# Zero rows stored two chunks apart, output weights split by halves, the mixer's first tile read back within the projection

## The diff under test

The two halves of the zeros are issued behind the stores of chunks 1 and 2 (counted from 0) instead of behind chunk 5. The first tile of `proj` is put into SBUF within `project`, at the place of the second ring buffer of weights, which has been split by then: seven chunks' columns by a load once chunk 6 is stored, the last chunk's by a copy out of PSUM on ScalarE. `mix_prompt` takes it from there. Of its gate pieces one is now done ahead of the tile, the others at its steps 1, 2 and 4, and the mLSTM scores of the first tile come ahead of the attention scores. In `route` the first tile's weights are split in sixteen blocks, first all of the left 512 columns and then the right ones, and its `merged` tile in two parts.

```diff
 def project
+        tile0 = S["first_proj_tile"]
...
+                    if n == NCH - 1 and t == 0:
+                        eng.wait_ge(w_lo_ready[1], NCH // 2)
+                        copy(tile0[:, 0:CW], banks[b][:, :CW]).then_inc(tile0_copied, 1)
+                        eng.wait_ge(tile0_copied, 1)
...
+                spare = a["expert_rows"][(NE - 1) * SLOTS:MAXB * SLOTS, :].rearrange("(b s) d -> s b d", s=SLOTS)
+                sp.wait_ge(zeros_ready, 1)
                 for n in range(NCH - 2):
                     sp.wait_ge(w_lo_ready[n % 2], n // 2 + 1)
                     load(n + 2)
                     store(n)
-                spare = a["expert_rows"][(NE - 1) * SLOTS:MAXB * SLOTS, :].rearrange("(b s) d -> s b d", s=SLOTS)
-                sp.wait_ge(zeros_ready, 1)
-                for i in range(2):
-                    sp.dma_start(spare[:, :, i * D // 2:(i + 1) * D // 2], bc(zeros[:], 1, MAXB - NE + 1)).then_inc(spare_filled, 16)
+                    if n in (1, 2):
+                        half = slice((n - 1) * D // 2, n * D // 2)
+                        sp.dma_start(spare[:, :, half], bc(zeros[:], 1, MAXB - NE + 1)).then_inc(spare_filled, 16)
...
                 store(NCH - 2)
+                sp.wait_ge(w_lo_ready[1], NCH // 2)
+                sp.wait_ge(stored[0], 32 * (NCH // 2))
+                sp.wait_ge(stored[1], 32 * (NCH // 2 - 1))
+                sp.dma_start(tile0[:, CW:CTOK], a["proj"][0:P, CW:CTOK]).then_inc(tile0_loaded, 16)
                 store(NCH - 1)
+                sp.wait_ge(tile0_loaded, 16)
 def mix_prompt
-        FIRST_STEPS = {1: 4, 4: 5}
+        FIRST_STEPS = {1: 3, 2: 4, 4: 5}
...
-                for u in range(2):
-                    load_tile(u, u)
-                for u in range(2):
-                    load_c_rows(u, u)
+                sp.sem_inc(pt_loaded[0], 16)
+                load_c_rows(0, 0)
+                load_tile(1, 1)
+                load_c_rows(1, 1)
...
                 def head(t, u, tt):
+                    act.wait_ge(pt_loaded[u], 16 * tt + 16)
+                    act.activation(sq[:], pt[u][:, 0:CV], ACT.Square, scale=DH ** -0.5).then_inc(s["sq_ready"], 1)
                     if at(t, 0):
                         for n in range(3):
                             take(0, *PIECES[n])
-                    act.wait_ge(pt_loaded[u], 16 * tt + 16)
-                    act.activation(sq[:], pt[u][:, 0:CV], ACT.Square, scale=DH ** -0.5).then_inc(s["sq_ready"], 1)
-                    if at(t, 0):
-                        take(0, *PIECES[3])
...
-                for n in range(FIRST_PIECES, 4):
+                for n in range(FIRST_PIECES, 3):
                     give(0, *PIECES[n])
...
+                    if at(t, 0):
+                        state_scores()
                     pe.wait_ge(s["qT_ready"], t + 1)
...
+                    if not at(t, 0):
+                        state_scores()
 def route
+    FIRST_K = (slice(0, 2), slice(2, KD))
...
-        stationary(0)
+        def w_out_hi(half, k):
+            cols = slice(512 * half, 512 * half + 512)
+            act.wait_ge(R.w_out_loaded[k], 16)
+            act.copy(w_hi[:, k, cols], w_out[:, k, cols]).then_inc(s["w_hi_ready"], 1)
+        for ks in FIRST_K:
+            act.copy(m_hi[0][:, ks, :], merged(0, P)[:, ks, :]).then_inc(s["first_hi_ready"], 1)
+            if ks.start == 0:
+                w_out_hi(0, 0)
+        for k in range(1, KD):
+            w_out_hi(0, k)
         for k in range(KD):
-            act.wait_ge(R.w_out_loaded[k], 16)
-            act.copy(w_hi[:, k, :], w_out[:, k, :]).then_inc(s["w_hi_ready"], 1)
+            w_out_hi(1, k)
         stationary(1)
...
```

More of the change, by code:

```diff
@@ L154, in project @@
         wg_hi_ready, wg_lo_ready = sem("pj_wg_hi_ready"), sem("pj_wg_lo_ready")
+        tile0_loaded, tile0_copied = sem("pj_tile0_loaded"), sem("pj_tile0_copied")
         w_view = a["w_in"][0].rearrange("(k p) c -> p k c", p=P)
@@ L597, in place @@
             return nc.alloc_sbuf_tensor_at(name, shape, F32, offset=used - 4 * int(np.prod(shape[1:])))
-        pt = [place(f"proj_tile{u}", [P, CTOK]) for u in range(2)]
+        used += 4 * CTOK
+        pt = [S["first_proj_tile"], place("proj_tile1", [P, CTOK])]
         w0_raw, w0_lo, w0_hi = (S["w_proj0"][n] for n in ("raw", "lo", "hi"))
@@ L962, in tile, with state_scores @@
                         finish(t - 1)
+                    def state_scores():
+                        pe.wait_ge(s["mqT_ready"], t + 1)
+                        pe.wait_ge(s["mkT_ready"], t + 1)
+                        pe.wait_ge(s["hT_done"], t + 1)
+                        for h in range(H):
+                            ins = pe.matmul(XC[:, h * P:(h + 1) * P], mkT[:, h, :], mqT[:, h, :], start=True, stop=True)
+                        ins.then_inc(s["st_full"], 1)
+                    if at(t, 0):
+                        state_scores()
                     pe.wait_ge(s["qT_ready"], t + 1)
                     pe.wait_ge(s["kT_ready"], t + 1)
-                    pe.wait_ge(s["mqT_ready"], t + 1)
-                    pe.wait_ge(s["mkT_ready"], t + 1)
                     for g in range(G):
@@ L1657, in route @@
         xt_full xhT_ready lg_full ng_ready gexp_ready dm_ready d_exp_ready tile_done ranks_full s_hot_ready
-        pair_done counts_full home_full home_ready idx_ready consts xn_stored""".split()
+        first_hi_ready first_lo_ready pair_done counts_full home_full home_ready idx_ready consts xn_stored""".split()
     s = {n: sem("r_" + n) for n in names}
@@ L1808, in stationary @@
             r = tile_rows(t)
-            dve.wait_ge(s["m_hi_ready"], t + 1)
+            dve.wait_ge(s["m_hi_ready"], t)
             dve.tensor_tensor(m_lo[t % 2][:, :, 0:r], merged(t, r), m_hi[t % 2][:, :, 0:r].bitcast(F32), ALU.subtract).then_inc(s["m_ready"], 1)
@@ L1874, in step, with w_out_lo @@
             turned(t, u, r)
-        stationary(0)
+        def w_out_lo(half, k):
+            cols = slice(512 * half, 512 * half + 512)
+            dve.wait_ge(s["w_hi_ready"], KD * half + k + 1)
+            dve.tensor_tensor(w_lo[:, k, cols], w_out[:, k, cols], w_hi[:, k, cols].bitcast(F32), ALU.subtract).then_inc(s["w_lo_ready"], 1)
+        for i, ks in enumerate(FIRST_K):
+            dve.wait_ge(s["first_hi_ready"], i + 1)
+            dve.tensor_tensor(m_lo[0][:, ks, :], merged(0, P)[:, ks, :], m_hi[0][:, ks, :].bitcast(F32), ALU.subtract).then_inc(s["m_ready" if i else "first_lo_ready"], 1)
+            if i == 0:
+                w_out_lo(0, 0)
+        for k in range(1, KD):
+            w_out_lo(0, k)
         for k in range(KD):
-            dve.wait_ge(s["w_hi_ready"], k + 1)
-            dve.tensor_tensor(w_lo[:, k, :], w_out[:, k, :], w_hi[:, k, :].bitcast(F32), ALU.subtract).then_inc(s["w_lo_ready"], 1)
+            w_out_lo(1, k)
         stationary(1)
@@ L1979, in product @@
         def product(t, u, r, half):
-            if half == 0:
+            first = isinstance(t, int) and t == 0
+            if half == 0 and not first:
                 pe.wait_ge(s["m_ready"], t + 1)
@@ L1983, in product @@
             for k in range(KD):
-                if half == 0 and isinstance(t, int) and t == 0:
-                    pe.wait_ge(s["w_lo_ready"], k + 1)
+                if first:
+                    if half == 0:
+                        pe.wait_ge(s["first_lo_ready" if k < FIRST_K[0].stop else "m_ready"], 1)
+                    pe.wait_ge(s["w_lo_ready"], KD * half + k + 1)
                 hi, lo = m_hi[u][:, k, 0:r], m_lo[u][:, k, 0:r]
@@ L2568, in build @@
             S["w_proj0"][n] = nc.alloc_sbuf_tensor_at(f"w_proj0_{n}", [P, KD, P], dt, offset=S["room_at"] + 4 * KD * P * i)
+        S["first_proj_tile"] = nc.alloc_sbuf_tensor_at("first_proj_tile", [P, CTOK], F32, offset=S["room_at"])
         R.merged0 = nc.alloc_sbuf_tensor_at("merged0", [P, 5, KD, P], F32, offset=S["room_at"] + 16 * D)
```

## What the kernel has to compute

```python
xn = rmsnorm(x, p["attn_norm_w"])
proj = xn @ p["w_in"]
q, k, v, mq, mk, mv, mo, mi, mf, ga, gb = jnp.split(proj, points, axis=-1)
q = rmsnorm(q.reshape(...), p["q_norm_w"]) * (HEAD_DIM ** -0.5)
k = rmsnorm(k.reshape(...), p["k_norm_w"])
attn = banded_window_attention(q, k, v, p["attn_sinks"])
h, C, n, m = mlstm_chunkwise(mq, mk, mv, i_pre, f_pre, C0, n0, m0)
h = rmsnorm(h, p["mlstm_norm_w"]) * sigmoid(mo)
merged = sigmoid(ga) * (attn @ p["w_proj_attn"]) + sigmoid(gb) * (h @ p["w_proj_mlstm"])
x = x + merged @ p["w_out"]
xn2 = rmsnorm(x, p["ffn_norm_w"])
y = x + hier_moe(xn2, ...)        # group top-1, expert top-2, SwiGLU experts
```

## Where the time went without the edit

| what | before |
|---|---|
| median of 3 runs | 1568.7 us |
| the profiled execution, time and span | 1570.53 us, 1568.8 us |
| TensorE, VectorE, ScalarE, GpSimd busy | 92%, 63%, 46%, 14% of the span |
| longest wait of TensorE for a bank copied out in `project`, 60 to 312 us | 5.2 us |
| granted clock at 280 to 290 us | 0.73 |
| granted clock at 350 to 360 us | 0.50 |
| granted clock at 780 to 785 us | 0.50 |
| DMA moved at 240 to 260 us | 307 to 330 GB/s |

### Its profile

How to read it: one execution, slowest core, us unless ns; L and a number is a source line. 1 busy time by engine, 2 the same in 40 slices (tenths; PEclk the granted TensorE clock), 3 DMA queues, 4 the chain that set the end, 5 groups by cost and what they waited for, 6 DMA issues and landing times.

```text
span 1568.8 us, 21988 instructions
## 1 busy us (share of the span) xinstructions
PE 1449.2 (92%) x8245; PEld 1238.8 (79%) x8245; DVE 994.4 (63%) x1335; ACT 726.8 (46%) x861; POOL 221.7 (14%) x245
## 2 busy tenths in 40 slices
PE   5999999879999999799899969999999999999990
PEld 5999999879999999789778846677777777777760
DVE  4522321135555665667556678888888888888874
ACT  6421121134444444332222117677777777777750
POOL 2600000011111110200110022021111121111123
PEclk8999999988999999899999969999999999999995
DMA  6222228242333321467651159999999999999947
GB/s 227 77 77 77 76 76 264 80 159 70 105 111 105 103 92 56 131 186 236 199 233 60 41 211 372 343 381 391 389 393 384 399 391 398 387 391 398 377 147 278
DMA packets 135751, 347.97 MB, mean 222 GB/s; under 512 B 13529, under 2 KB 91805, under 8 KB 110017
## 3 DMA queue, kind: packets, MB, share of 16 engines
q1 hardware_dynamic: 125416, 312.50, 55.1%
q0 software_dynamic: 6160, 21.89, 4.6%
q10 hardware_dynamic: 4120, 12.85, 2.1%
HBM read 292.91 MB, written 55.28 MB: 222 GB/s over the span
## 4 chain that ended last, share of the span: by engine, by line
PE 41%; DVE 5%; DMA 2%; POOL 1%; issue 1%; ACT 1%; DVEq 0%; POOLq 0%; ACTq 0%
PE xt_ey L2448 3%; PE xt_ey L2447 3%; PE xt_ey L2449 3%; PE y_h_up L2426 3%; PE y_h_up L2425 3%; PE y_h_up L2427 3%; DVE e_w_lo L2318 2%; PE logits_gate L2425 2%; PE logits_gate L2427 2%; PE logits_gate L2426 2%; PE ranks_gate L2425 2%; PE ranks_gate L2427 2%; PE ranks_gate L2426 2%; PE y_x L2414 2%; PE y_x L1987 1%; PE y_x L1988 1%
## 5 line engine op out<-in xcount | busy, mean ns | idle before, releaser
L2318 DVE TENSOR_TENSOR e_w_lo<-mixed,e_w_hi 128x2048 fp32r<-128x2048 f32 x64 | 145.5, 2292 | 5.6 <-ACT e_w_hi L2252 4.1
L2318 DVE TENSOR_TENSOR e_w_lo<-w_out,e_w_hi 128x2048 fp32r<-128x2048 f32 x64 | 143.6, 2283 | 2.1 <-ACT e_w_hi L2252 2.1
L928 PE MATMUL gate_banks<-f_hi,wg_hi 128*128 128x360 f32 (+1 forms) x368 | 124.4, 338 | 1.9 <-PEq L98 1.5
L2252 ACT CAST e_w_hi<-mixed 128x2048 fp32r<-128x2048 f32 x62 | 116.9, 1910 | 15.9 <-ACT e_y_rows L2273 8.9
L2252 ACT CAST e_w_hi<-w_out 128x2048 fp32r<-128x2048 f32 x64 | 121.7, 1904 | 0.7 <-ACT e_y_rows L2273 0.7
L929 PE MATMUL gate_banks<-f_lo,wg_hi 128*128 128x360 f32 (+1 forms) x368 | 121.0, 329 | 0.0
L930 PE MATMUL gate_banks<-f_hi,wg_lo 128*128 128x360 f32 (+1 forms) x368 | 120.9, 329 | 0.0
L2176 POOL CAST idx<-token_of_slot 96x1 uint32 (+1 forms) x31 | 51.3, 1656 | 415.2 <-PE y_x L2414 390.5
L2447 PE MATMUL xt_ey<-e_w_hi,e_hT_hi 128*96 128x512 f32 x256 | 104.0, 406 | 1.4 <-DVE e_hT_lo L2327 1.4
L2448 PE MATMUL xt_ey<-e_w_lo,e_hT_hi 128*96 128x512 f32 x256 | 102.5, 400 | 0.0
L2449 PE MATMUL xt_ey<-e_w_hi,e_hT_lo 128*96 128x512 f32 x256 | 101.4, 396 | 0.0
(11 more groups left out here) (598 smaller groups left out, 3692.3 us busy)
## 6 DMA issues: line engine op xcount, KB each, us to landing
w_out<-in_w_down_e SPq DMA_DIRECT2D x64, 1024.0 KB, 8.8
mixed<-in_w_gate_e SPq DMA_DIRECT2D x32, 1024.0 KB, 7.8
mixed<-in_w_up_e SPq DMA_DIRECT2D x32, 1024.0 KB, 9.2
w_gate<-in_w_gate_e SPq DMA_DIRECT2D x32, 1024.0 KB, 7.4
w_up<-in_w_up_e SPq DMA_DIRECT2D x32, 1024.0 KB
expert_rows<-e_y_rows ACTq DMA_DIRECT2D x32, 384.0 KB, 7.5
proj<-mixed SPq DMA_DIRECT2D x8, 1408.0 KB, 6.1
proj_tile<-proj SPq DMA_DIRECT2D x8, 1408.0 KB, 6.2
```

The lines of the kernel that those rows point to most:

```text
L928: pe.matmul(bank, wg_hi[j][:, k, :], hi, start=(k == 0), stop=False)
L2252: act.copy(hi(i, step, j), raw(i, u, j)).then_inc(hi_ready[i], 1)
L2318: dve.tensor_tensor(lo(i, u, j), raw(i, u, j), hi(i, step, j).bitcast(F32), ALU.subtract).then_inc(lo_ready[i], 1)
```

## Expected

TensorE was taken to bound the kernel nearly everywhere (92% busy), so its idle and half-clock stretches count. The terms 7 + 11 + 4 = 22 us gave 1547 us, range 1538 to 1556.

## On the chip

The edit saved 1.7% of the run time.

The changed kernel takes 1541.52 us (median of 4 runs, 1540.2 to 1542.69) against 1568.55 us before in the same measurement (1568.2 to 1568.99): a ratio of 0.9832, 95% interval 0.9815 to 0.9848, or 27.0 us less. The profiled execution has a span of 1540.9 us, 27.9 us less than before.

A forecast was written before the change was run, and what follows sets the result against it.

The forecast's parts named there:

- 7 us in the projection: End of the projection: zeros issued ahead of the gate weights; moving them gains 5.2 plus some 2 of clock, about 7 us.
- 11 in the mixer's first tile: Mixer's first tile: squares some 6 us earlier, a gate piece fills the second wait, clock may hold; about 11 us.
- 4 at the start of the routing: Start of the routing: with the weights split by halves, tile 1 starts about 4 us earlier.
- the three places: Projection, mixer's first tile and routing, where TensorE stands idle or runs at half clock: 7 + 11 + 4 us.
- what was said to hold TensorE up in the first two: Projection: 5.2 us idle, zeros delaying gate weights; mixer: 2.8 us for normed keys, 3.2 us for the softmax.
- start some 6 us earlier: Mixer's first tile: with the tile already there, the squares start near 320.5 us instead of 326.4.
- 4 to 6 us more come back: Mixer's first tile: gain if the clock then holds, beyond the probabilities' transposes coming about 7 us earlier.
- The feared collision: Strongest way to slower: zeros delay weight loads, TensorE waits 15 us or more in two chunks, about 1580 us; slower 0.02.
- some 35 us: Projection, after the second and third stores: each half of zeros has about 35 us before the next split, needs about 15.
- paces TensorE: Start of the routing: VectorE's eight low halves, 9.3 us, pace TensorE, which starts at 782.8 and still owes the second half.
- proceed together: Start of the routing: split by halves, VectorE and TensorE advance together and tile 1 starts about 4 us earlier.
- The gains reached the end: Experts: paced by TensorE and transfers that start later in program order, so the 22 us should reach the end.

## Review

### Why the prediction was right in its total, and where its steps were off

The forecast was 1547 us, range 1538 to 1556, made of 7 us in the projection, 11 in the mixer's first tile and 4 at the start of the routing; measured were 1541.5 us, 27.0 less than before. The direction and the three places were right, and so was what was said to hold TensorE up in the first two. The mixer's term was too small (11 us against 15.6), and the routing's too large (4 against 2.3), with a wrong step behind it. That the three places come to 23.8 us against a forecast of 22 is in part luck, as these errors go opposite ways, and the other 4.1 us between the traces have no cause that was shown.

- **Main cause: the mixer's first tile.** The first tile of the mixer went from 48.5 to 32.9 us, 15.6 of the 27.9 us between the two traces. It was to start some 6 us earlier, as its rows of the projection are already in SBUF, and a piece of the gate projection was to fill TensorE's wait for the softmax. The term that was mis-sized is the clock behind that wait: "4 to 6 us more come back". The waits were about right (idle time of TensorE fell by 5.8 us, from 8.8 to 3.0), but the clock gave back 9.9 us: the same matmuls kept TensorE busy for 39.7 us at a mean granted clock of 0.75 before and for 29.9 us at 1.00 after. The forecast named the 32 value products and the probabilities' transposes ahead of them, and these gave back 3.3 us (7.06 to 3.79) and 1.7 us (3.7 to 2.0), within its 4 to 6. What it left out ran at half clock too: the mLSTM's products and the first gate products behind them, some 2 us more, and a stretch around the scores, behind the wait of 2.8 us for the normed keys (granted clock 0.55 from 332 to 340 us), some 3. In all, TensorE was busy for 15.6 us at 0.51 in the 16.5 us from the probabilities' transposes to the first gate products.
- **How the two parts of it work together.** The parts are the tile read back early, and the new dealing of the gate projection's pieces between the tile's steps. With the pieces dealt the old way and the tile still early, the first tile took 44.6 us: TensorE waited 4.6 us for the softmax, then ran 16 us at half clock. With the new dealing and the tile loaded in the mixer, it took 40.4 us: 5.9 us more of waits than with both, only 1.5 of clock. So, against 48.5 us before, the early tile alone brings 3.9 us, the dealing alone 8.2, and both 15.6, which is 3.5 more than the sum. The gate piece moved into the wait is worth 4.6 us as a filled wait and 7.1 us as a clock that stays up. The order of the mLSTM scores ahead of the attention scores was in all of these runs, and its own share wasn't tried.
- **On the clock.** In the kernel before, the granted clock went from full to half behind the wait of 3.2 us that ended at 347 us, and it was back by 363.5 us, when gate products ran. The Trainium skill, "TensorE: Matmul & The Clock Gate", section "HAM oscillation — how this bites in real kernels", tells the same of waits for data between groups of matmuls: the clock goes back to half rate, and the next group starts slow. The traces agree: with the old dealing the clock is at 0.51 behind the wait of 4.6 us, and with the new one, where a gate piece fills that wait, at 1.00.
- **Projection, forecast 7 us.** Right, and so was the reason: the zeros were issued ahead of the gate weights, for which ScalarE and then TensorE waited. With the zeros alone put back in that place, ScalarE waited 14.4 us for these weights again, TensorE 5.6 us for ScalarE, and the way from TensorE's transposes of the gate rows (at 51 us) to its first product in the mixer took 268.7 us, as before the change (268.8), against 261.2 in three kernels with the zeros early: 7.5 us. The two profiled executions themselves differ by only 5.8 us there; why is told in the last section. The feared collision, zeros holding back the next weight load beyond its slack, did not come, but it was nearer than forecast. Of some 35 us each half was to need about 15; it took 23.7 and 23.8 us from issue to landing, and the load behind it landed 6.7 us (first half) and 3.6 us (second half) ahead of the split that reads it. TensorE's waits for a free bank sank from 7.0 to 1.8 us.
- **How the zeros held up the weights.** The trace shows it already at the issue: behind the two transfers of zeros (12.2 us to issue) the sync queue took 13.6 us to issue one small store, so that the gate weights left at 267.3 us; with the zeros sent earlier they leave at 242.8 us. The Trainium skill, "DMA: Bandwidth & Descriptors", section "Two DMAs through the same engine are not ordered", says that within one queue of one engine descriptors start in order. The trace agrees in that the weights landed behind the zeros, at 283.5 us against 281.7; no run separates this from the late issue.
- **Start of the routing, forecast 4 us, measured 2.3.** The split did set it: with the weights split in whole blocks again, and the merged tile in one piece, it took 18.0 us against 15.6. The step that failed: that VectorE, which makes the low halves of the weights, paces TensorE, and that split by halves both "proceed together" and gain 4 us. TensorE was the slower one. Before the change it was busy for 13.8 of the 17.9 us, so that all its idle time there was 4.1 us, 3.6 of them ahead of its first product. The new order took that start down to 1.8 us; the products themselves took 13.7 us of busy time again, the first 4.1 at a granted clock of 0.50, and from 762 us on there was no gap left to save. VectorE's last low half ended at 767.8 us, TensorE's products of the first tile at 771.6.
- **The rest.** The gains reached the end, as forecast. The 4.1 us beyond the three places lie in stages with the same code, which differ by 1.3 to 4.3 us from kernel to kernel; no cause is shown for them.

### What to carry to other kernels

A gap of a few microseconds on a busy TensorE should be priced with the stretch behind it, by the granted clock of the windows there: here 4.6 us of wait cost 11.7, while 5.9 us of waits elsewhere in the same tile cost 7.4. Independent work is worth most where the longest dependent wait is, so that it fills it, rather than ahead of the stage. A bulk transfer that nobody waits for belongs where the queue has nothing urgent behind it; look at the issue times on the queue, and at how long before its use the load behind it lands (here 3.6 us).

### What the runs showed of the hardware that was not expected

How long the clock stayed down differed much between two waits of nearly the same length. With the old dealing, behind a wait of 4.6 us, TensorE was busy for 15.4 of 16.2 us with transposes, value products and the mLSTM's products, and the clock stayed at 0.51 until gate products had begun. With the tile loaded in the mixer, behind a wait of 4.8 us, it was at 0.51 for 3 us and full from the end of the mLSTM scores on. What decides between the two isn't settled by these runs.

The same wait can cost the clock in one execution and not in another. In the projection TensorE waits 1.78 us at about 211 us in each of the six traces. The two rows are windows of the changed kernel and, below it, of the kernel before:

```profile
210.00:220.00 10.00, 8.22 (x42) 7.93 (x41) 0.53 (x1) 3.30 (x5) 0.00 (x0) 0.83 0.06 19
```

```profile
210.00:220.00 10.00, 8.22 (x51) 7.93 (x51) 0.53 (x1) 3.19 (x5) 0.00 (x0) 1.00 0.04 14
```

Of the six traces only that of the changed kernel fell to 0.83 there, with 42 matmuls in the window instead of 51: at 0.16 us each (as they follow one another there at full clock) some 1.4 us. From TensorE's transposes of the gate rows to its first product in the mixer that kernel took 262.8 us, 1.5 more than the 261.2 of the three experiments with early zeros, where the clock stayed at 1.00 in this window. So this loss accounts for its mixer starting at 314.4 us and not at 312.8, as with the weights whole; in the two experiments where the mixer starts at 311.6 and 311.7 us, another 1.1 us lie ahead of 51 us, and these runs don't show their cause.
